# Turning the hidden blocks of a feed-forward on VectorE and ScalarE, with the down products a chunk later

## The diff under test

In chunks 1 to 8 of each feed-forward (`squared(j)`), TensorE no longer turns the hidden blocks. VectorE turns every 32x32 square of both token blocks inside its place by one `transpose` of 128x512; sixteen ScalarE copies of 32 partitions x 128 elements put the squares into their places; one ScalarE copy makes the high part of both blocks and one VectorE subtraction the low part. The down products of both blocks of chunk j come after all gate and up products of chunk j + 1. The stream of weight units is put in the order of use (`gate_up_unit`, `down_unit`), and the split hidden blocks have two sets of places in turn. Chunks 0, 9 and 10 keep TensorE's transposes.

```diff
--- before.py
+++ after.py
@@ -55,6 +55,16 @@
 OUT2_ORDER = [4, 5, 6, 7, 0, 1, 2, 3]
 
 
+def gate_up_unit(e, j, q):
+
+    return FIRST_UNIT[e] + 6 * j + q - (2 if 1 < j < LAST else 0)
+
+
+def down_unit(e, j, i):
+
+    return FIRST_UNIT[e] + 6 * j + 4 + i + (4 if 0 < j < LAST - 1 else 0)
+
+
 def unit_gains():
 
 
@@ -62,8 +72,23 @@
     for e in FFN_STAGE:
         for j in range(CHUNKS):
             for q in range(4):
-                out[FIRST_UNIT[e] + 6 * j + q] = (e, 2 * q)
+                out[gate_up_unit(e, j, q)] = (e, 2 * q)
     return out
+
+
+def squared(j):
+
+    return 0 < j < LAST - 1
+
+
+def squared_count(f, j):
+
+    return (LAST - 2) * f + j
+
+
+def turned_count(f, j):
+
+    return 3 * f + (0, LAST - 1, LAST).index(j) + 1
 
 
 def mixer_turn(e):
@@ -218,6 +243,10 @@
         self.silu_done = [Signal(nc, f"silu_done_{t}") for t in two]
         self.hid_done = [Signal(nc, f"hidden_done_{t}") for t in two]
         self.turned = [Signal(nc, f"hidden_turned_{t}") for t in two]
+        self.squared = Signal(nc, "hidden_squares_turned")
+        self.placed = Signal(nc, "hidden_squares_placed")
+        self.both_high = Signal(nc, "hidden_high_both")
+        self.both_low = Signal(nc, "hidden_low_both")
         self.hid_high = [Signal(nc, f"hidden_high_{t}") for t in two]
         self.hid_low = [Signal(nc, f"hidden_low_{t}") for t in two]
         self.acc_done = [Signal(nc, f"acc_done_{t}") for t in two]
@@ -278,8 +307,10 @@
         self.mg = self.carve(0, 2, D)
         self.s = self.carve(2048, 2, CW)
         self.hid = self.carve(2560, 2, CW)
-        self.hh = self.fr[:, 0:768].rearrange("p (t n) -> p t n", t=3)
-        self.hl = self.fr[:, 768:1536].rearrange("p (t n) -> p t n", t=3)
+        self.squares = self.carve(3072, 2, CW)
+        self.hid_t = self.carve(3584, 2, CW)
+        self.hh = self.fr[:, 0:1024].rearrange("p (t n) -> p t n", t=4)
+        self.hl = self.fr[:, 1024:2048].rearrange("p (t n) -> p t n", t=4)
         self.pm, self.pr = self.stat[:, 0:2], self.stat[:, 2:4]
         self.xm, self.xr = self.stat[:, 4:6], self.stat[:, 6:8]
         self.pss = self.stat[:, 8:12].rearrange("p (t n) -> p t n", t=2)
@@ -412,7 +443,18 @@
 
 def hidden_place(j, t):
 
-    return 2 if t and j == CHUNKS - 1 else t
+    return 2 * (j % 2) + t
+
+
+def both_places(j):
+
+    return slice(2 * (j % 2), 2 * (j % 2) + 2)
+
+
+def square(a, of_partitions, of_columns):
+
+    blocks = a.rearrange("p t (i n) -> p (t i) n", i=2)
+    return blocks[32 * of_partitions:32 * of_partitions + 32, :, 32 * of_columns:32 * of_columns + 32]
 
 
 def by_head(a, n):
@@ -473,7 +515,7 @@
     def gate_up(f, j, t, q):
 
         e = FFN_STAGE[f]
-        u = FIRST_UNIT[e] + 6 * j + q
+        u = gate_up_unit(e, j, q)
         if q == 0 and 11 * f + j:
             pe.wait_ge(*s.hid_done[t].at(11 * f + j))
         if j == 0 and piece_of(e, t, q) is not None:
@@ -500,9 +542,12 @@
     def down(f, j, t, half):
 
         place = hidden_place(j, t)
-        pe.wait_ge(*s.hid_low[t].at(11 * f + j + 1))
+        if squared(j):
+            pe.wait_ge(*s.both_low.at(squared_count(f, j)))
+        else:
+            pe.wait_ge(*s.hid_low[t].at(turned_count(f, j)))
         for i in range(2):
-            u = FIRST_UNIT[FFN_STAGE[f]] + 6 * j + 4 + i
+            u = down_unit(FFN_STAGE[f], j, i)
             if half == 0 and (t == 0 or j in (0, LAST)):
                 pe.wait_ge(*s.low_done.at(u + 1))
             p = product(m.acc[t][half][:, :], m.hh[:, place, tok(i)], m.hl[:, place, tok(i)],
@@ -616,21 +661,34 @@
         down(0, 0, 0, 1)
 
     def steady(f):
-        for j in range(1, LAST):
-            gate_up(f, j, 0, 0)
-            gate_up(f, j, 0, 1)
-            turn_hidden(f, j - 1, 1)
-            gate_up(f, j, 0, 2)
-            gate_up(f, j, 0, 3)
-            down(f, j - 1, 1, 0)
-            down(f, j - 1, 1, 1)
-            gate_up(f, j, 1, 0)
-            gate_up(f, j, 1, 1)
-            turn_hidden(f, j, 0)
-            gate_up(f, j, 1, 2)
-            gate_up(f, j, 1, 3)
-            down(f, j, 0, 0)
-            down(f, j, 0, 1)
+        gate_up(f, 1, 0, 0)
+        gate_up(f, 1, 0, 1)
+        turn_hidden(f, 0, 1)
+        gate_up(f, 1, 0, 2)
+        gate_up(f, 1, 0, 3)
+        down(f, 0, 1, 0)
+        down(f, 0, 1, 1)
+        for q in range(4):
+            gate_up(f, 1, 1, q)
+        for j in range(2, LAST - 1):
+            for t in range(2):
+                for q in range(4):
+                    gate_up(f, j, t, q)
+            for t in range(2):
+                down(f, j - 1, t, 0)
+                down(f, j - 1, t, 1)
+        for q in range(4):
+            gate_up(f, LAST - 1, 0, q)
+        gate_up(f, LAST - 1, 1, 0)
+        gate_up(f, LAST - 1, 1, 1)
+        turn_hidden(f, LAST - 1, 0)
+        gate_up(f, LAST - 1, 1, 2)
+        gate_up(f, LAST - 1, 1, 3)
+        for t in range(2):
+            down(f, LAST - 2, t, 0)
+            down(f, LAST - 2, t, 1)
+        down(f, LAST - 1, 0, 0)
+        down(f, LAST - 1, 0, 1)
 
     def post(f, e):
 
@@ -1346,8 +1404,20 @@
         go(m.s[:, t, :], m.gu[t][:, 0:CW], ACT.Silu, scale=m.xr[:, t:t + 1]).then_inc(*s.silu_done[t].up())
 
     def hidden_high(f, j, t):
-        act.wait_ge(*s.turned[t].at(11 * f + j + 1))
+        act.wait_ge(*s.turned[t].at(turned_count(f, j)))
         go(m.hh[:, hidden_place(j, t), :], m.tr[t][:, 0:CW], ACT.Copy).then_inc(*s.hid_high[t].up())
+
+    def place_squares(f, j):
+
+        act.wait_ge(*s.squared.at(squared_count(f, j)))
+        for units in range(4):
+            for tokens in range(4):
+                a = go(square(m.hid_t, units, tokens), square(m.squares, tokens, units), ACT.Copy)
+        a.then_inc(*s.placed.up())
+
+    def both_high(f, j):
+        act.wait_ge(*s.placed.at(squared_count(f, j)))
+        go(m.hh[:, both_places(j), :], m.hid_t, ACT.Copy).then_inc(*s.both_high.up())
 
     def load_gain(e):
 
@@ -1397,13 +1467,21 @@
     def steady(f):
         e = FFN_STAGE[f]
         for j in range(1, LAST):
+            split(1)
+            if squared(j - 1):
+                both_high(f, j - 1)
+            else:
+                hidden_high(f, j - 1, 1)
+            split(1)
+            silu(f, j, 0)
+            split(1)
+            if not squared(j):
+                hidden_high(f, j, 0)
+            split(1)
+            silu(f, j, 1)
             split(2)
-            hidden_high(f, j - 1, 1)
-            silu(f, j, 0)
-            split(2)
-            hidden_high(f, j, 0)
-            split(2)
-            silu(f, j, 1)
+            if squared(j):
+                place_squares(f, j)
             if j == 2 and e < POSTS:
                 load_gain(e)
             if AFTER[f] in ("mix1", "mix2"):
@@ -2046,8 +2124,19 @@
         stt(m.hid[:, t, :], m.gu[t][:, CW:2 * CW], m.xr[:, t:t + 1], m.s[:, t, :], ALU.mult,
             ALU.mult).then_inc(*s.hid_done[t].up())
 
+    def turn_squares(f, j):
+
+        for t in range(2):
+            vec.wait_ge(*s.hid_done[t].at(11 * f + j + 1))
+        vec.transpose(m.squares, m.hid).then_inc(*s.squared.up())
+
+    def both_low(f, j):
+        vec.wait_ge(*s.both_high.at(squared_count(f, j)))
+        places = both_places(j)
+        tt(m.hl[:, places, :], m.hid_t, m.hh[:, places, :].bitcast(F32), ALU.subtract).then_inc(*s.both_low.up())
+
     def hidden_low(f, j, t):
-        vec.wait_ge(*s.hid_high[t].at(11 * f + j + 1))
+        vec.wait_ge(*s.hid_high[t].at(turned_count(f, j)))
         place = hidden_place(j, t)
         tt(m.hl[:, place, :], m.tr[t][:, 0:CW], m.hh[:, place, :].bitcast(F32), ALU.subtract).then_inc(
             *s.hid_low[t].up())
@@ -2092,13 +2181,21 @@
 
     def steady(f):
         for j in range(1, LAST):
+            split(1)
+            if squared(j - 1):
+                both_low(f, j - 1)
+            else:
+                hidden_low(f, j - 1, 1)
+            split(1)
+            hidden(f, j, 0)
+            split(1)
+            if not squared(j):
+                hidden_low(f, j, 0)
+            split(1)
+            hidden(f, j, 1)
+            if squared(j):
+                turn_squares(f, j)
             split(2)
-            hidden_low(f, j - 1, 1)
-            hidden(f, j, 0)
-            split(2)
-            hidden_low(f, j, 0)
-            split(2)
-            hidden(f, j, 1)
             if f == 1 and j == 7:
                 vec.wait_ge(*s.trig.at(1))
                 ts(m.trig[:, 2, :, :], m.trig[:, 1, :, :], -1.0, None, ALU.mult).then_inc(*s.trig.up())
@@ -3050,10 +3147,14 @@
             at[0] += 1
 
     def ffn(w_gate, w_up, w_down):
+        first = at[0]
         for j in range(CHUNKS):
             c = slice(j * CW, (j + 1) * CW)
+            at[0] = first + gate_up_unit(0, j, 0)
             put(*pairs_of(np.concatenate([w_gate[:, c], w_up[:, c]], 1)))
+            at[0] = first + down_unit(0, j, 0)
             put(w_down[j * CW:j * CW + P], w_down[j * CW + P:(j + 1) * CW])
```

(1 more changed line is left out.)

## What the kernel has to compute

```python
D_MODEL = 1024; SEQ = 256; DEPTH = 2; D_FF = 2816

def swiglu(x, w_gu, w_down):                      # first block, w_gu = [gate | up]
    g, u = jnp.split(x @ w_gu, 2, axis=-1)
    return (jax.nn.silu(g) * u) @ w_down

def swiglu_ffn(h, w_gate, w_up, w_down):          # second block
    return (jax.nn.silu(h @ w_gate) * (h @ w_up)) @ w_down

def first_block(x, ...):
    for l in range(DEPTH):
        f = swiglu(rms_norm(x, ffn1_pre_g[l]), ffn1_w_gu[l], ffn1_w_down[l])
        x = x + 0.5 * rms_norm(f, ffn1_post_g[l])
        m = hybrid_mixer(rms_norm(x, mix_pre_g[l]), ...)
        x = x + rms_norm(m, mix_post_g[l])
        f = swiglu(rms_norm(x, ffn2_pre_g[l]), ffn2_w_gu[l], ffn2_w_down[l])
        x = x + 0.5 * rms_norm(f, ffn2_post_g[l])
    return x

def second_block(x, positions, ...):
    for l in range(DEPTH):
        x = x + 0.5 * swiglu_ffn(rms_norm_2(x, ffn1_norm[l]), ...)
        h = rms_norm_2(x, mix_norm[l])
        ...                                       # retention and latent attention
        x = x + 0.5 * swiglu_ffn(rms_norm_2(x, ffn2_norm[l]), ...)
    return x
```

## Where the time went without the edit

| | |
|---|---|
| time, median of 3 runs | 1927.63 us (1927.29 to 1927.99) |
| span of the profiled execution | 1925.8 us |
| granted TensorE clock, mean | 1.000 |
| TensorE matmul (PE) busy | 1917.2 us, 100% |
| VectorE (DVE) busy | 1200.1 us, 62% |
| ScalarE (ACT) busy | 1101.0 us, 57% |
| GpSimd (POOL) busy | 160.6 us, 8% |
| ScalarE silu of one 128x256 block, mean | 0.473 us |
| VectorE low part of one 128x256 hidden block, mean | 0.420 us |
| share of the chain that ended last | PE 93%, DVE 4%, DMA 1%, ACT 1%, issue 1% |

### Profiler output for the unedited kernel

How to read it: one execution, slowest core, us unless ns; L and a number is a source line. 1 busy time by engine, 2 the same in 40 slices (tenths; PEclk the granted TensorE clock), 3 DMA queues, 4 the chain that set the end, 5 groups by cost and what they waited for, 6 DMA issues and landing times.

```text
span 1925.8 us, 24460 instructions
## 1 busy us (share of the span) xinstructions
PE 1917.2 (100%) x9294; PEld 1599.3 (83%) x9294; DVE 1200.1 (62%) x1872; ACT 1101.0 (57%) x1892; POOL 160.6 (8%) x193
## 2 busy tenths in 40 slices
PE   9999999999999999999999999999999999999999
PEld 7888998888888898888888888888888888888887
DVE  6555787556655668655655567665565555856554
ACT  6555876455655587555655566555455555655543
POOL 1220030000000013000000014100000000600000
PEclk9999999999999999999999999999999999999999
DMA  7665545554665553655466645355556554535553
GB/s 282 209 208 172 190 136 185 194 196 165 206 215 195 175 190 115 229 195 179 152 198 202 208 139 181 116 186 185 185 177 206 192 189 141 183 118 187 186 196 110
DMA packets 97780, 350.22 MB, mean 182 GB/s; under 512 B 10880, under 2 KB 12032, under 8 KB 97408
## 3 DMA queue, kind: packets, MB, share of 16 engines
q1 hardware_dynamic: 95184, 340.13, 52.8%
q10 hardware_dynamic: 2448, 8.53, 1.5%
q0 software_dynamic: 32, 0.00, 0.0%
HBM read 347.57 MB, written 1.05 MB: 181 GB/s over the span
## 4 chain that ended last, share of the span: by engine, by line
PE 93%; DVE 4%; DMA 1%; ACT 1%; issue 1%; SPq 0%; POOL 0%; DVEq 0%; POOLq 0%; ACTq 0%
PE ps_gu L450 17%; PE ps_gu L452 17%; PE ps_gu L451 17%; PE ps_acc L450 10%; PE ps_acc L452 10%; PE ps_acc L451 10%; PE ps_tr L497 2%; PE ps_gu L739 1%; PE ps_gu L741 1%; PE ps_gu L740 1%; DMA sb_raw<-stream 1%; DVE sb_wl L1993 1%; PE ps_acc L470 1%; PE ps_tr L450 0%; PE ps_tr L451 0%
## 5 line engine op out<-in xcount | busy, mean ns | idle before, releaser
L450 PE MATMUL ps_gu<-sb_wh,sb_xh 128*128 128x512 f32 (+2 forms) x1592 | 637.3, 400 | 0.3 <-DVE sb_wl L1990 0.3
L452 PE MATMUL ps_gu<-sb_wh,sb_xl 128*128 128x512 f32 (+2 forms) x1592 | 620.3, 390 | 0.0
L451 PE MATMUL ps_gu<-sb_wl,sb_xh 128*128 128x512 f32 (+2 forms) x1592 | 617.9, 388 | 0.0
L1988 DVE SCALAR_TENSOR_TENSOR sb_wl<-sb_raw,sb_const,sb_wh 128x512 fp32r<-128x512 f32 x346 | 258.7, 748 | 238.4 <-ACT sb_wh L1308 238.1
L1993 DVE TENSOR_TENSOR sb_wl<-sb_raw,sb_wh 128x1024 fp32r<-128x1024 f32 (+2 forms) x294 | 354.5, 1223 | 40.5 <-ACT sb_wh L1311 39.2
L452 PEld LDWEIGHTS ps_gu<-sb_wh,sb_xl 128*128 128x128 f32 x1592 | 298.7, 188 | 62.7
L1311 ACT ACTIVATE sb_wh<-sb_raw 128x1024 fp32r<-128x1024 f32 (+2 forms) x294 | 304.6, 1044 | 79.8 <-DMA sb_raw<-stream 63.0
L451 PEld LDWEIGHTS ps_gu<-sb_wl,sb_xh 128*128 128x128 f32 x1592 | 299.9, 188 | 54.4
L450 PEld LDWEIGHTS ps_gu<-sb_wh,sb_xh 128*128 128x128 f32 x1592 | 299.0, 188 | 55.4 <-issue 1.2
L1307 ACT ACTIVATE sb_wh<-sb_raw,sb_const 128x512 fp32r<-128x512 f32 x346 | 247.5, 715 | 153.8 <-PE ps_acc L452 144.3
L450 PE MATMUL ps_acc<-sb_wh,sb_fr 128*128 128x512 f32 (+1 forms) x768 | 300.0, 391 | 1.8 <-DVE sb_scratch L2513 0.8
(11 more groups left out here) (278 smaller groups left out, 1557.1 us busy)
## 6 DMA issues: line engine op xcount, KB each, us to landing
sb_raw<-stream SPq DMA_DIRECT2D x620, 512.0 KB, 4.4
sb_raw<-stream SPq DMA_DIRECT2D x8, 416.0 KB, 3.8
sb_raw<-stream SPq DMA_DIRECT2D x8, 390.0 KB, 3.6
sb_scratch<-stream SPq DMA_DIRECT2D x6, 512.0 KB, 8.1
sb_gpost<-post_gains ACTq DMA_DIRECT2D x6, 512.0 KB, 6.7
sb_params<-params ACTq DMA_DIRECT2D x2, 1128.5 KB, 8.2
sb_scratch<-gain_rows ACTq DMA_DIRECT2D x4, 512.0 KB, 7.0
sb_raw<-stream SPq DMA_DIRECT2D x4, 384.0 KB, 3.0
```

The costliest lines, as they stand in the source:

```text
L450: pe.matmul(out, xh, wh, start=start, stop=False)
L451: pe.matmul(out, xh, wl, start=False, stop=False)
L452: return pe.matmul(out, xl, wh, start=False, stop=stop)
L1988: stt(m.wl[:, u % RING, 0:512], m.unit(u)[:, 0:512], m.gpre[:, e, k:k + 1], m.wh[:, u % RING, 0:512].bitcast(F32), ALU.mult, ALU.subtract)
```

## Measured

New time over old: 0.983, so faster.

| | before | after |
|---|---|---|
| time, median | 1927.50 us | 1894.68 us (1893.67 to 1895.45) |
| ratio to before, 95% interval | | 0.983 [0.9816, 0.9843] |
| span of the profiled execution | 1925.8 us | 1892.4 us |
| TensorE busy | 1917.2 us | 1884.3 us |
| ScalarE busy | 1101.0 us | 1394.5 us |

A forecast was written before the change was run, and what follows sets the result against it. TensorE, busy all of the span, was taken to bound the kernel. From 1927.6 us, 32 us of transposes were taken off and 2 us of new waits added, giving 1898 us, range 1893 to 1908.

The forecast's parts named there:

- The size of the removed work: On TensorE in chunks 1 to 8 of eight feed-forwards: leaving out both transpose pairs saves 0.5 us a chunk, 32 us.
- faster: The outcome that the changed kernel takes less time than before, given 0.90, against same 0.03 and slower 0.07.
- An allowance of 2 us for new waits at the ends of feed-forwards: At the ends of feed-forwards: new waits were expected, and 2 us were added to the forecast time for them.
- ScalarE and VectorE have room: Per chunk, ScalarE comes to 13.9 to 15.6 us of 16.34, and VectorE goes from about 10 to 11 us.
- The bounds for one copy: On ScalarE: a 128-column copy takes about 0.28 us by the column step, or 0.39 us by the slowest narrow group.
- The turned block has some 16 us: Down products a chunk later leave some 16 us after the block's last gate product, for a way of 10 to 12 us.
- The way to the other side: Quarter-height copies cost 0.5 us each, ScalarE becomes the bound at 17.4 us a chunk, about 1935 us; slower given 0.07.
- ScalarE's lead: In the slower case of about 1935 us: eight units by which ScalarE is ahead, taken off the added time.

## Looking back

### Why the prediction was right, and where its steps were off

**The main cause.** The kernel got 32.8 us faster because TensorE, which bounds it, no longer makes the 128 pairs of transposes of chunks 1 to 8. With those transposes left out of the kernel before, its order kept and nothing put in their place (its results are then wrong), it took 1893.85 us, against 1894.68 us with the whole change and 1927.3 us before. With the new order and the late down products but TensorE's transposes kept, it took 1925.85 us, ratio 0.9993 [0.9984, 1.0003] to before.

**The size of the removed work: right.** The prediction took 0.5 us a chunk from the chain (16.86 us between transposes less 72 products at 0.227 us), 32 us in 64 chunks, and not the bare slot of 0.22 us a pair, which gives 28 us. The changed kernel's chunk is 16.32 us, 0.54 us less. A pair costs 0.26 us in most places, as the products behind it come a little slower too; 128 x 0.26 = 33.3 us, and the spans differ by 33.4 us. The gain was forecast at 1.5% and is 1.7%, with an interval for the ratio, 0.9816 to 0.9843, that lies below 1 but within 2% of it: "faster", with its 0.90, holds for a gain of this size, not for one of over 2%.

**An allowance of 2 us for new waits at the ends of feed-forwards: wrong, and no row stood behind it.** The forecast of 1898 us is 3.3 us above the measured 1894.7 us; 2 us are this allowance, 0.8 us the gain of 32.8 instead of 32 us, and the rest is rounding. In the changed kernel the down products sit idle 0.2 us in all, so there was nothing to allow for.

**ScalarE and VectorE have room: right, with a little more room than was said.** Sixteen copies were put at 4.5 to 6.2 us and take 5.09 us; ScalarE's busy time grew by 293.5 us, 4.6 us a chunk. It was to need 13.9 to 15.6 us a chunk and needs 13.65 us, so it idles 2.7 us in a steady chunk: the forecast added up mean durations, which overlap. The bounds for one copy were rough: the step of 0.88 ns a column leads from 0.384 us down to 0.27 us for 128 columns, not 0.28, and it starts from an operation that reads PSUM; the upper one, 0.39 us, was not the slowest narrow group (one from PSUM has 0.40 us). The copy's 0.307 us lies between either way. VectorE's busy time grew by 32.1 us, 0.5 us a chunk where about 1 was said.

**"The turned block has some 16 us": wrong for chunk 1.** In chunks 2 to 8, 16.3 us lie between the last gate product and the down products, and the path (silu, VectorE's transpose, sixteen copies, high and low part, with splits of weights between) takes 10.8 us. In chunk 1 there are 10.9 us, as no down products of an earlier chunk stand between. The low part ended at 48.61 us and TensorE's weight load, waiting for it, started at 48.66. The prediction overlooked this; that it cost next to nothing was luck, as the path happened to be as long as the time it had. With the down products half a chunk earlier TensorE waited some 5.4 us in each of 64 chunks and the kernel took 2378 us: the delay is what hides the path.

**The way to the other side: its price was wrong.** The prediction said that copies of 0.5 us would make ScalarE, at 17.4 us a chunk, the bound and give about 1935 us. Its own terms give 17.4 - 16.34 = 1.06 us for each of 64 chunks, 68 us; the 31 us taken off for ScalarE's lead have no row behind them. With 24 copies a chunk in place of 16, 7.6 us of copying instead of those 8.0, the changed kernel took 2027 us. Four things were missing. Chunk 1 has no margin, so TensorE waits there for all of the added work, 2.54 us in each feed-forward. ScalarE, once late, also waits for weight loads (95 us in the run, against 38 us in the changed kernel), as a load starts only when VectorE frees its place in a ring of four; the one followed was waited for 1.8 us. At the end of a feed-forward TensorE's own transposes wait 4.5 to 5.6 us for the late block. And TensorE works at 1.2 GHz for a while after a longer wait. By that run, as an estimate, copies a half slower would have turned the gain of 33 us into a loss of 100 us rather than of 7.

### What to carry to other kernels

Where one engine is busy without a gap, read the price of an operation on it from the distance between its neighbours over a whole period, not from its own slot: here 0.26 us against 0.22 us a pair. Work moved to idle engines is free only while its path ends before the consumer starts, and the place to measure this is the first and last period of a pipeline and not the steady one: here no margin in chunk 1 against 5.5 us in a steady chunk. The idle share of an engine is not room to fill to the top: 2.5 us of added work a chunk, against 2.7 us of idle time, cost 132 us.

### What the runs showed of the hardware that was not expected

- After a wait of 5.4 us TensorE's products came every 0.43 us instead of 0.227 us for some eight products, with a granted clock of 0.56 in that stretch, near the lower level of 1.2 GHz; such a wait cost 2.0 us beyond its own length in the mean of 64 (1.5 to 2.8 us). With 24 copies, five of eight waits of 2.54 us cost 1.5 to 1.8 us more than their length, the other three and those of 0.4 to 1.3 us under 0.2 us.
- The granted clock is 1.00 with the transposes too, yet a pair and the twelve products behind it take 2.97 to 2.99 us in nearly all places, 0.04 us more than their slots add up to (0.22 + 2.72).
- A ScalarE copy of 32 partitions x 128 elements takes 0.307 us and one of 128 x 512 takes 0.616 us: sixteen small ones move the same block in eight times the time.
